# A two-layer decoder trunk: the order of work ahead of the experts, the routing chain, and products without a reader

## The diff under test

- The input projection's column chunks come in the order k, low-rank, r, v. The shifting DMAs move from ScalarE's queue to GpSimd's, and GpSimd does the mixing of r and v (and in layer 1 the value residual). VectorE's list is laid out anew between the weight splits.
- The transpositions of the two halves of an activation, and the waits for them, are taken apart by half and by token tile at the start of layer 0, of layer 1, of the cross-attention and of the dense part.
- The dense gate and up products become one product of 512 columns. The hidden activations have two buffers.
- In the routing VectorE makes the first selection from the positions directly; the overflow ranking goes to GpSimd. TensorE does three fp32 products without a reader ahead of the wait for the selected experts, and two ahead of the wait for the first selection.
- In the experts the result is split into y_hi and y_lo and scattered with the transposed Psel (slotT) in two products; the gate is applied in the add to x.
- The recurrence's and cross-attention's spare places take the remaining projection steps in other portions. The bulk of the constants is loaded after 8 blocks instead of 4.

The core of the diff:

```diff
-        chunks_in = [(0, 512), (512, 512), (1024, 512), (1536, 256), (1792, 512), (2304, 512), (2816, 512)]
+        chunks_in = [(512, 512), (1536, 256), (0, 512), (1024, 512), (1792, 512), (2304, 512), (2816, 512)]
+        K_, LORA_, R_, V_, VR_ = range(5)
+        shift_cols = chunks_in[0:4] + [(RC, VR)]
...
 
-        GU = [(0, 0), (0, 1), (1, 0), (1, 1)]
-
-        def gu_block(w, c, g, half):
-            c0 = g * (w.shape[-1] // 2) + c * FC
-            return w[half * 512:(half + 1) * 512, c0:c0 + FC].rearrange("(k p) f -> p k f", p=P)
+        def gu_block(w, c, k0):
+
+            return [rows(w, k0, g * FD + c * FC, FC) for g in range(2)]
...
+            def x_T(name, t, g, added):
+
+                B.wait_evacuated(pe, added)
+                transposes((*name, t, g), [x[:, t, (4 * g + i) * P:(4 * g + i + 1) * P] for i in range(4)])
+
             def x_half(name, g, added):
-
-                for t in range(TT):
-                    B.wait_evacuated(pe, added(g, t))
-                half_T(name, x, g)
+                for t in range(TT):
+                    x_T(name, t, g, added(g, t))
 
...
-                    if first and c == 0 and kb % 4 == 0:
-                        h_ready(src, kb // 4)
                     wh, wl = take("w", cw)
                     for t in range(TT):
+                        if first and c == 0 and kb % 4 == 0:
+                            B.wait_evacuated(pe, (*src, t, kb // 4))
...
             for l in range(DEPTH):
 
-                for g in range(2):
-                    if l:
-                        x_half(("hT", l, 0), g, lambda g, t: ("fy", 2 * t + g))
-                    else:
-                        pe.wait_ge(x_in_s[g], 16)
-                        half_T(("hT", l, 0), x, g)
-                project(("in", l), chunks_in[0:4], ("hT", l, 0))
+                in_steps = project_steps(("in", l), chunks_in[0:4], ("hT", l, 0))
+                rest = project_steps(("inb", l), chunks_in[4:], ("hT", l, 0), first=False)
+                kv = project_steps(("kv", l), half_chunks(4), ("mT", l))
+                if l == 0:
+                    pe.wait_ge(x_in_s[0], 16)
+                    half_T(("hT", 0, 0), x, 0)
+                some(in_steps, 1)
+                if l == 0:
+                    pe.wait_ge(x_in_s[1], 16)
+                    half_T(("hT", 0, 0), x, 1)
+                else:
+                    x_half(("hT", l, 0), 1, lambda g, t: ("fy", 2 * t + g))
+                some(in_steps, 7)
                 if l:
                     pe.wait_ge(raw_ready, 4)
                     pe.wait_ge(side_ready, 1)
...
+                xq_steps = project_steps(("xq", l), half_chunks(2), ("hT", l, 2))
+                some(xq_steps, 1)
                 x_half(("hT", l, 2), 1, lambda g, t: ("op", l, g, t))
-                xq_steps = project_steps(("xq", l), half_chunks(2), ("hT", l, 2))
-                some(xq_steps, 7)
+                some(xq_steps, 6)
...
                     for c in range(nch):
-                        banks = [B.open(pe, ("gu", c, t), t) for t in range(TT)]
-                        for j, (g, half) in enumerate(GU):
+                        banks = [B.open(pe, ("gu", c, t), t + (2 if c == 0 else 0)) for t in range(TT)]
+                        for kb in range(0, KD, 2):
                             wh, wl = take("gu")
                             for t in range(TT):
-                                for k in range(4):
-                                    last = product(banks[t][:, g * FC:(g + 1) * FC], lhs_h(half * 4 + k, t), (wh[:, k, :], wl[:, k, :]),
-                                                   half == 0 and k == 0, half == 1 and k == 3)
-                                if j == 3:
+                                if c == 0 and kb % 4 == 0:
+                                    B.wait_evacuated(pe, ("hT", 0, 3, t, kb // 4))
+                                for k in range(2):
+                                    last = product(banks[t][:, :], lhs_h(kb + k, t), (wh[:, k, :], wl[:, k, :]), kb + k == 0, kb + k == KD - 1)
+                                if kb == KD - 2:
                                     B.filled(last, ("gu", c, t))
...
+            bank = B.open(pe, ("pos",), 7)
+            for _ in range(3):
+                pe.matmul(bank[:, :], ident, cst[:, 0:512], start=True, stop=True)
             pe.wait_ge(rt_sel, 1)
-            bank = B.open(pe, ("pos",), 7)
...
-                    B.filled(pe.matmul(bank[:, :], PgT[:, t * P:(t + 1) * P], Ysb[:, n * 512:(n + 1) * 512], start=True, stop=True), ("sc", t, n))
-
+                    to, ns = slotT[:, t * P:(t + 1) * P], slice(n * 512, (n + 1) * 512)
+                    pe.matmul(bank[:, :], to, y_hi[:, ns], start=True, stop=False)
+                    B.filled(pe.matmul(bank[:, :], to, y_lo[:, ns], start=False, stop=True), ("sc", t, n))
+
+            no_result = nbf[:, 3072:3584]
+            for _ in range(2):
+                pe.matmul(psum[3][:, :], ident, cst[:, 0:512], start=True, stop=True)
             pe.wait_ge(sel_done, 1)
...
-                if n == RING:
+                if n == 2 * RING:
...
+            def mix(l, g):
+
+                pool.wait_ge(shifted_in[g], 48 * (l + 1))
+                c0, cw = shift_cols[g]
+                p_, q_ = pv[:, :, c0:c0 + cw], prev[:, :, c0:c0 + cw]
+                step(pool.tensor_tensor(q_, q_, p_, SUB))
+                step(pool.tensor_tensor(q_, q_, bc(mu[:, c0:c0 + cw].unsqueeze(1), TT, cw), MUL))
+                return pool.tensor_tensor(p_, p_, q_, ADD)
+
...
+                shift_in(l, LORA_)
+                if l:
+                    shift_in(l, VR_)
+                pool.wait_ge(mu_in, 16 * (l + 1))
+                shift_in(l, R_)
+                mix(l, R_).then_inc(r_ready, 1)
+                shift_in(l, V_)
+                if l == 0:
+                    step(mix(l, V_))
+                    pool.tensor_copy(v_first[:, :, :], pv[:, :, 2 * RW:3 * RW]).then_inc(v_ready, 1)
+                else:
+                    step(mix(l, V_))
+                    v_, dv = pv[:, :, 2 * RW:3 * RW], hT[:, 1024:2048].rearrange("p (t c) -> p t c", t=TT)
+                    step(pool.tensor_tensor(dv, v_first[:, :, :], v_, SUB))
+                    pool.wait_ge(vmix_done, TT)
+                    step(pool.tensor_tensor(dv, dv, vmix, MUL))
+                    pool.tensor_tensor(v_, v_, dv, ADD).then_inc(v_ready, 1)
...
+            picked = sc[:, 352:400].rearrange("p (q t e) -> p q t e", q=3, t=TT)
+            pool.wait_ge(over_in, 1)
+            for r in range(NOVER):
+                step(pool.tensor_scalar(R, rank, float(r), None, ALU.is_equal))
+                step(pool.tensor_tensor(R, R, ov, MUL))
+                step(pool.tensor_tensor(picked, IT[:, :, :, 0:NE], bc(R.unsqueeze(1).unsqueeze(1), 3, TT, NE), MUL))
+                step(pool.tensor_tensor(tmp, R, iota8, MUL))
+                for h in (4, 2):
+                    step(pool.tensor_tensor(picked[:, :, :, 0:h], picked[:, :, :, 0:h], picked[:, :, :, h:2 * h], ADD))
+                    step(pool.tensor_tensor(tmp[:, 0:h], tmp[:, 0:h], tmp[:, h:2 * h], ADD))
+                step(pool.tensor_tensor(IT[:, :, :, NE + r], picked[:, :, :, 0], picked[:, :, :, 1], ADD))
+                step(pool.tensor_scalar(IT[:, 0, :, NE + r], IT[:, 0, :, NE + r], -float(P), None, ADD))
+                step(pool.tensor_tensor(itf[:, r + 1:r + 2], tmp[:, 0:1], tmp[:, 1:2], ADD))
+            pool.tensor_copy(sb_items[:, :], itf[0:1, :]).then_inc(items_in, 1)
...
+                def mix(g):
+
+                    dve.wait_ge(shifted_in[g], 48 if g == VR_ else 48 * (l + 1))
+                    c0, cw = shift_cols[g]
+                    p_, q_ = pv[:, :, c0:c0 + cw], prev[:, :, c0:c0 + cw]
+                    tt(q_, q_, p_, SUB)
+                    yield
+                    tt(q_, q_, bc(mu[:, c0:c0 + cw].unsqueeze(1), TT, cw), MUL)
+                    last = dve.tensor_tensor(p_, p_, q_, ADD)
+                    if g == K_:
+                        step(last)
+                    else:
+                        last.then_inc(lora_ready, 1)
+                    yield
+                k_mix, lora_mix, vr_mix = mix(K_), mix(LORA_), mix(VR_)
+                next(k_mix)
+                split_to(base + 10)
+                next(k_mix)
                 dve.wait_ge(vec_in, 16 * (l + 1))
-                dve.wait_ge(mu_in, 16 * (l + 1))
-
-                for g, (c0, cw) in enumerate(chunks_in[0:4] + ([(RC, VR)] if l else [])):
-                    ahead(("in", l, g + 1, 1) if g < 3 else ("lt", l))
-                    dve.wait_ge(shifted_in[g], 48 * (l + 1) if g < 4 else 48)
-                    p_, q_ = pv[:, :, c0:c0 + cw], prev[:, :, c0:c0 + cw]
-                    mu_ = mu[:, c0:c0 + cw].unsqueeze(1)
-                    tt(q_, q_, p_, SUB)
-                    tt(q_, q_, bc(mu_, TT, cw), MUL)
-                    if g < 3:
-                        tt(p_, p_, q_, ADD)
```

(125 more changed lines are left out.)

335 lines of the change are left out of this document (171 added, 164 removed).

## What the kernel has to compute

```python
for l in range(2):
    h = rms_norm(x, mix_norm[l])
    proj = h @ w_in                      # r, k, v, low-rank columns | q, k, v of the attention
    p_rwkv = token_shift(proj[..., :RWKV_COLS], shift_mu[l])   # p + (prev - p) * mu
    y_rwkv, v_l = rwkv7_time_mix(p_rwkv, v_first, v_mix_logit, ...)
    y_diff = diff_attention(proj[..., RWKV_COLS:IN_COLS], ...)
    x = x + concat([y_rwkv, y_diff]) @ out_proj[l]
    x = x + memory_cross_attention(rms_norm(x, xattn_norm[l]), rms_norm(mem, mem_norm[l]), ...)
    h = rms_norm(x, ffn_norm[l])
    x = x + (swiglu(h, w_gu, w_down) if l == 0 else moe_swiglu(h, ...))

def moe_swiglu(h, w_router, w_gu, w_down):
    vals, idx = lax.top_k(h @ w_router, 2)              # 2 of 8 experts for each token
    gates = einsum('bske,bsk->bse', one_hot(idx, 8), softmax(vals))
    return sum(gates[..., e:e + 1] * swiglu(h, w_gu[e], w_down[e]) for e in range(8))
```

## The kernel as it stood

| what | value |
|---|---|
| time, median of 3 runs | 2137.33 us (2130.75 to 2857.82) |
| the profiled execution, its time | 2133.89 us |
| its span, mean granted clock | 2131.9 us, 0.961 |
| PE busy | 1957.5 us (92%) |
| DVE busy | 1612.9 us (76%) |
| ACT busy | 1275.9 us (60%) |
| POOL busy | 111.5 us (5%) |
| chain that ended last, shares | PE 56%, DVE 9%, issue 2%, ACT 2% |
| PE busy in 0 to 1100 us | 937.5 us |
| PE busy in 1100 to 2131 us | 1020.0 of 1031 us |

### Its profile

The page is one execution under the profiler, slowest core; times in us unless marked ns, Lnnn a source line. Parts: engine busy times, 40 slices in busy tenths (PEclk is TensorE's granted clock), DMA queues, the critical chain, the costliest instruction groups (busy, mean ns, idle before and its releaser), DMA issues.

```text
span 2131.9 us, 30794 instructions
## 1 busy us (share of the span) xinstructions
PE 1957.5 (92%) x9976; PEld 1625.7 (76%) x9976; DVE 1612.9 (76%) x2233; ACT 1275.9 (60%) x1793; POOL 111.5 (5%) x95
## 2 busy tenths in 40 slices
PE   5888988879998888988869999999999999999998
PEld 4677867669996578867657878888787887878886
DVE  4786586546655676586559989898898989999897
ACT  3542374345554433374237878777787777778775
POOL 1021220000001011320000000000000000000000
PEclk8999999989998799999969999999999999999999
DMA  7430035235554330034159999999999999989994
GB/s 248 142 109 21 11 122 170 83 116 178 183 184 140 119 109 21 11 119 129 55 186 337 372 323 374 333 348 348 343 378 321 365 339 347 370 316 382 321 362 166
DMA packets 223611, 474.35 MB, mean 222 GB/s; under 512 B 15605, under 2 KB 40817, under 8 KB 223141
## 3 DMA queue, kind: packets, MB, share of 16 engines
q1 hardware_dynamic: 218064, 458.49, 61.2%
q0 software_dynamic: 1648, 9.96, 1.4%
q10 hardware_dynamic: 3813, 4.79, 0.8%
HBM read 468.44 MB, written 1.05 MB: 220 GB/s over the span
## 4 chain that ended last, share of the span: by engine, by line
PE 56%; DVE 9%; issue 2%; ACT 2%; ACTq 0%; DVEq 0%
PE psum L398 16%; PE psum L400 15%; PE psum L399 15%; PE psum L865 2%; PE psum L875 1%; PE psum L909 1%; PE psum L422 1%; DVE x L1907 1%; DVE w_lo L375 1%; DVE NB L1397 1%; DVE SH L1426 1%; DVE st L1403 1%; PE psum L591 1%; DVE w_lo L359 1%; DVE w_lo L354 0%
## 5 line engine op out<-in xcount | busy, mean ns | idle before, releaser
L398 PE MATMUL psum<-w_hi,h_hi 128*128 128x512 f32 (+1 forms) x1992 | 768.4, 386 | 51.1 <-DVE w_lo L359 30.9
L399 PE MATMUL psum<-w_lo,h_hi 128*128 128x512 f32 (+1 forms) x1992 | 747.8, 375 | 0.0
L400 PE MATMUL psum<-w_hi,h_lo 128*128 128x512 f32 (+1 forms) x1992 | 747.0, 375 | 0.0
L398 PEld LDWEIGHTS psum<-w_hi,h_hi 128*128 128x128 f32 x1992 | 384.5, 193 | 139.7 <-DVE w_lo L359 30.6
L400 PEld LDWEIGHTS psum<-w_hi,h_lo 128*128 128x128 f32 x1992 | 383.9, 193 | 67.6
L399 PEld LDWEIGHTS psum<-w_lo,h_hi 128*128 128x128 f32 x1992 | 384.6, 193 | 66.4 <-issue 4.5
L359 DVE SCALAR_TENSOR_TENSOR w_lo<-ring,col,w_hi 128x256 fp32r<-128x256 f32 (+1 forms) x320 | 169.4, 586 | 156.7 <-ACT w_hi L346 144.9
L346 ACT ACTIVATE w_hi<-ring,col 128x256 fp32r<-128x256 f32 (+1 forms) x320 | 166.6, 584 | 182.0 <-PE psum L400 171.5
L375 DVE TENSOR_TENSOR w_lo<-ring,w_hi 128x1024 fp32r<-128x1024 f32 x144 | 171.7, 1221 | 13.5 <-ACT w_hi L371 8.2
L354 DVE TENSOR_TENSOR w_lo<-ring,w_hi 128x1024 fp32r<-128x1024 f32 x86 | 106.6, 1249 | 87.5 <-ACT w_hi L341 87.1
L371 ACT ACTIVATE w_hi<-ring 128x1024 fp32r<-128x1024 f32 x144 | 151.1, 1060 | 28.7 <-PE psum L400 28.6
(11 more groups left out here) (291 smaller groups left out, 2541.8 us busy)
## 6 DMA issues: line engine op xcount, KB each, us to landing
ring<-in_expert_w_gu SPq DMA_DIRECT2D x128, 512.0 KB, 5.4
SH<-in_expert_w_gu SPq DMA_DIRECT2D x120, 512.0 KB, 5.8
proj<-in_expert_w_gu SPq DMA_DIRECT2D x104, 512.0 KB, 6.0
dproj<-in_expert_w_gu SPq DMA_DIRECT2D x72, 512.0 KB, 5.8
dproj<-in_expert_w_down SPq DMA_DIRECT2D x72, 512.0 KB, 5.0
ring<-in_expert_w_down SPq DMA_DIRECT2D x64, 512.0 KB, 5.0
ring<-in_in_proj SPq DMA_DIRECT2D x48, 512.0 KB, 4.4
ring<-in_dense_w_gu SPq DMA_DIRECT2D x44, 512.0 KB, 3.5
```

The costliest lines, as they stand in the source:

```text
L398: pe.matmul(o, h[0], w[0], start=start, stop=False, skip_group_check=True)
L399: pe.matmul(o, h[0], w[1], start=False, stop=False, skip_group_check=True)
L400: return pe.matmul(o, h[1], w[0], start=False, stop=stop, skip_group_check=True)
```

## A guess before measuring

TensorE was taken as the limit in the expert loop, and its waits, mostly for VectorE, before it. 12 + 15 + 27 + 4 = 58 us off the profiled 2133.9 us gave 2076 us, range 2048 to 2106.

## Measured

The edit saved 2.7% of the run time.

The changed kernel takes 2075.82 us (median of 4 runs, 2072.96 to 2076.78); the kernel before took 2134.87 us beside it. The ratio is 0.9727, with a 95% interval of 0.9704 to 0.9751: 59 us off. One of the four executions of the kernel before fell far out, at 2857.82 us, and the ratio leaves it out. The profiled execution took 2072.96 us, with a span of 2070.9 us and a mean granted clock of 0.963.

The account below looks back on a forecast made before the run.

Parts of the forecast that it names:

- Routing, forecast 12 us: Routing: ranking, gates and item table off the chain save about 8 us, reordered head 2 to 3, clock 2 to 3.
- the five products that nobody reads: Routing: they may lift the clock for the 6 us of gathering that follow, worth 2 to 3 us.
- this danger: Routing: three of the five products without a reader may outlast the wait they fill; no size given.
- Scatter, forecast 15 us: Expert loop: 72 scatter instructions fall from a mean 595 ns in fp32 to 390 ns split, saving 15 us.
- Layers, forecast 27 us: Layers: column order, GpSimd's mixing, halves awaited apart and earlier splits remove half of 56.8 us of TensorE waits.
- Dense width, forecast 4 us: Dense part: products of 512 instead of 256 columns give some 4 us, an estimate.
- The rival: Layers: GpSimd's slow mixing comes after the recurrence is ready, VectorE slows; 2120 or 2180 us; within 2% 0.25, slower 0.03.
- Its milder case: Layers: 20 us lost in each layer to GpSimd's mixing gives 2120 us, within 2%, an outcome given 0.25.

## Looking back

### Why the prediction was right, and where its terms were wrong

The forecast was 2076 us, from 58 us in four terms; the kernel came to 2075.8 us. The main cause of the gain is three parts, each of which was undone by itself: the path of the residual adds to TensorE (undone, the kernel took 2100.6 us, 24.8 us more, of which 20.4 us lie in the stages that were set back), the experts' scatter in split instead of fp32 products (2092.0 us, 16.2 more, 13.1 of them in the expert loop) and the routing chain freed of the overflow ranking (2086.6 us, 10.8 more, 11.3 in its stages). With all three undone together the kernel took 2118.3 us, 42.5 more; the stages' figures add up to 44.8. The headline, the new order of the projection's columns with GpSimd's mixing, gave no net gain: input projection, recurrence and attention together took 14.2 us longer in layer 0 and 10.7 us in layer 1. That the total was met almost to the microsecond is luck, as the end of this section shows.

- **Routing, forecast 12 us.** Right: 10.8 us when undone. The ranking, which stood ahead of the first selection matrix, now runs on GpSimd beside the gathering; from the first logits to the first gathering product went from 26.2 to 15.5 us. The part of this term that was wrong is the clock: 2 to 3 us were counted for the five products that nobody reads, and without them the kernel took 2075.6 us, the same. They do raise the granted clock from the lower level, 1.2 GHz, to 2.4 GHz at about 1059 us, and the gathering takes 3.7 instead of 6.1 us, but three of them last until 1059.7 us where the selection was ready at 1057.3 us. The prediction had named this danger, that they outlast the wait that they fill. In a sentence of the Trainium skill, "TensorE: Matmul & The Clock Gate", section "What's actually happening", the throttled state is the default and activity releases it; this case's trace agrees, the clock standing at 0.50 from 1071.7 to 1102.4 us of the kernel before, where TensorE was busy for 10.2 of the 26.2 us ahead of the gathering.
- **Scatter, forecast 15 us.** Right: 16.2 us when undone, 13.1 us by the expert loop's length in the traces. The estimate took the difference of two mean durations, 595 against 390 ns, 72 times. The starts in the traces give the same size: from the scatter's first product to the second product behind it 1.95 us before and 1.16 us after, 18 times. An fp32 product of 512 columns is two instructions of 0.43 us each from start to start, a split one takes 0.23 us. The Trainium skill, "FP8 and Floating Point Precision", section "TensorE Precision Notes", says that true fp32 makes four passes; the trace agrees, 0.86 us being 3.8 times 0.23.
- **Layers, forecast 27 us, as a half of two waits.** At the adds the gain came near the forecast, 20 to 25 us when undone, but the step was wrong. The prediction took about half of the sum of the wait for split weights (30.9 us) and the wait for the residual adds (25.9 us), and named the column order and splits further ahead as reasons. The weights' wait hardly shrank: with a second row of it, it went from 36.0 to 34.1 us. The residual adds' wait went to nothing, and there the splits run less far ahead, not further. The column order ended TensorE's wait of 10.7 us for the mixed low-rank columns, and a wait of 10.6 us took its place one step on. Whole stages around the adds became shorter by more than the wait, since TensorE also kept its full clock: from the end of layer 0's cross-attention to the first hidden transposition 61.7 us before, with 17 us at half clock, and 41.3 us after, with none. What removed the wait is not one edit. With the transpositions placed as before the kernel took 2080.9 us, with the splits ahead of the adds as before 2075.5 us, with both and the old choice of banks 2100.6 us: each alone is covered by the others. The share of the banks was not tried alone, and 13 of the 33 us that these stages gained stay when all three are undone; their cause is open.
- **Dense width, forecast 4 us.** Right: a chunk went from 17.41 to 16.88 us, and with products of 256 columns it took 17.47 us; the kernel was 4.4 us longer with them. What this term left out is the other 10 us of the stage, at its end, where TensorE had waited 3.1 us for the last hidden activations and 4.3 us for x (the latter a part of the 25.9 us).
- **The rival: GpSimd's mixing makes the recurrence late and slows VectorE beside it.** Its milder case was 20 us lost in each layer; the loss was 14.2 and 10.7 us. GpSimd was not late: it was done 21 and 17 us ahead of the recurrence's first product. VectorE did slow: a split of 128x512 took 2.82 us beside GpSimd's work and 0.75 us otherwise, and TensorE waited 5.0 us in each layer for such a split. But this lies in the input projection, which all the same became shorter, by 6.8 and 5.9 us. The loss comes behind it, in the recurrence and attention, where in layer 0 up to 13 us more are lost at half clock. The Trainium skill, "TensorE: Matmul & The Clock Gate", section "Terms", puts the penalty at the throttled time times one minus the granted share; by that, 26 us more at 0.50 are 13 us, which agrees with the stretches' growth of 21 us less 5.5 us of waits and 2.7 us of moved work. Why the clock fell more often there is not settled. In the changed kernel it fell at 127.1 us, in a wait of 1.67 us behind 3.7 us of products on 64 rows; before, the same products, with a wait of 0.36 us, ran at full clock.

So the total was right because errors cancelled. By the stages of the traces, the layers without the dense width gave 18 us instead of 27: some 33 us around the residual adds and 10 us at the end of the dense part, less 25 us lost in the recurrences, which the sum did not hold. The experts' stage gave 27 us instead of 15: besides the scatter's 13 us, its loop was 9 us shorter and the way to its first product 5 us, partly by shorter waits and less time at half clock, which no run takes apart. The 12 us for the routing came to 10.7 us and the 4 us for the width to 5 or 6 us.

### What to carry to other kernels

Look at what stands ahead of a dependent step in an in-order engine's list: a split that runs further ahead but can start only when TensorE finishes the very block whose sum is to be added makes that sum late. Moving the add ahead of it, and one block of other work in front of its reader, removed the whole wait here. Two guards against the same wait each seem worthless when they are undone alone, so undo them together before calling either useless. Work that moves to GpSimd is not free for VectorE beside it: look at the lengths of VectorE's instructions there. On a stage where TensorE never waits, price the products by their starts; a product that nobody reads helps only if it ends before the wait that it fills.

### What the runs showed of the hardware that was not expected

The same instructions took different times, and the half clock differed with them. Up to the output projection of layer 0 the changed kernel and its eight variants have the same instructions in the same order, and their profiled executions reach that point at 326.5, 327.9, 330.1, 325.9, 326.6, 331.5, 326.8, 323.2 and 320.5 us. In the shortest of these 54.6 us are at half clock, in the longest 81.9 us; the longest stretch at half clock in the recurrence is 17.1 us (127.1 to 144.2 us) in the first of them and 6.8 us in the last. The kernel before got there at 312.3 us with 41.0 us at half clock. So a difference of a few microseconds between two kernels here is better read from the stage that was changed than from one execution's time.

VectorE's split of 128x512 took nearly four times as long beside GpSimd's elementwise work, 2.82 against 0.75 us, and its shortest instructions were hit as well: one over 128x16 took 1.19 us beside it and 0.17 us otherwise. GpSimd's own passes over 128x1024 took 2.4 us at 61 us, beside such short ones, and 3.4 us at 90 us, beside VectorE's long ones.
